# Hybrid attention and mLSTM step on 8 cores: the gates' product and the norms ahead of the last key group, the mask made on GpSimd, the first modulation block in two halves

**Trace summary.** The page is one execution under the profiler, slowest core; times in us unless marked ns, Lnnn a source line. Parts: engine busy times, 40 slices in busy tenths (PEclk is TensorE's granted clock), DMA queues, the critical chain, the costliest instruction groups (busy, mean ns, idle before and its releaser), DMA issues.

```text
span 749.4 us, 11320 instructions; the slowest of 8 cores (744.4 to 749.4 us)
## 1 busy us (share of the span) xinstructions
PE 689.4 (92%) x4349; PEld 495.2 (66%) x4349; DVE 550.7 (73%) x896; ACT 386.8 (52%) x524; POOL 94.9 (13%) x98
## 2 busy tenths in 40 slices
PE   4799999999999979898999899999999997989994
PEld 0488888888887835464665555569999744545662
DVE  0266665665667937988789988888999929879875
ACT  0230221230235625556577577667777735667772
POOL 2132202202204102301010000002222001000000
PEclk9799999999999988899999999999999999999998
DMA  7997999999998584788999899996778948999992
GB/s 232 334 310 240 315 336 298 325 330 301 331 332 227 175 243 123 241 248 273 284 296 307 283 309 307 303 293 184 240 234 232 278 153 242 288 327 338 330 326 86
DMA packets 57413, 203.41 MB, mean 271 GB/s; under 512 B 6888, under 2 KB 7144, under 8 KB 57160
## 3 DMA queue, kind: packets, MB, share of 16 engines
q1 hardware_dynamic: 55632, 195.92, 83.1%
q0 software_dynamic: 1728, 6.78, 3.3%
HBM read 200.90 MB, written 1.77 MB: 270 GB/s over the span
## 4 chain that ended last, share of the span: by engine, by line
PE 66%; DVE 15%; DMA 7%; ACT 7%; issue 5%; SPq 1%; POOLq 0%; ACTq 0%; POOL 0%; DVEq 0%
PE bank L565 65%; DVE w_lo L1293 8%; DMA raw<-w_own 5%; ACT w_hi L1053 4%; DMA wide_slots<-w_kv 2%; SPq L545 1%; PE bank L593 1%; ACT junk L1053 1%; DVE negM L1431 0%; DVE o_tmp L1735 0%; DVE o_tmp L1736 0%; ACT km_t L1053 0%; ACT e_att L1053 0%; DVE km_sel L1457 0%; DVE comb_p L1658 0%
## 5 line engine op out<-in xcount | busy, mean ns | idle before, releaser
L1053 ACT ACTIVATE w_hi<-raw 128x1024 fp32r<-128x1024 f32 (+1 forms) x259 | 264.2, 1030 | 197.8 <-PE bank L565 105.5
L1293 DVE TENSOR_TENSOR w_lo<-raw,w_hi 128x1024 fp32r<-128x1024 f32 (+1 forms) x259 | 305.3, 1202 | 45.6 <-ACT w_hi L1053 44.1
L565 PE MATMUL bank<-w_hi,own_hi 128*72 128x512 f32 x272 | 115.0, 423 | 7.0 <-DVE w_lo L1293 6.6
L565 PE MATMUL bank<-w_lo,own_hi 128*72 128x512 f32 x272 | 109.5, 403 | 0.0
L565 PE MATMUL bank<-w_hi,own_lo 128*72 128x512 f32 x272 | 108.9, 400 | 0.0
L565 PE MATMUL bank<-h_hi,w_hi 128*128 128x256 f32 x448 | 95.4, 294 | 3.0 <-DVE h_lo L1329 3.0
L565 PE MATMUL bank<-h_lo,w_hi 128*128 128x256 f32 x448 | 91.2, 285 | 0.0
L565 PE MATMUL bank<-h_hi,w_lo 128*128 128x256 f32 x448 | 91.2, 285 | 0.0
L565 PEld LDWEIGHTS bank<-h_hi,w_hi 128*128 128x128 f32 x448 | 70.4, 191 | 23.6 <-issue 23.3
L1362 DVE TENSOR_TENSOR ka_t<-ka_t,bank 128x256 f32<-128x256 f32 x112 | 42.7, 423 | 49.0 <-PE bank L565 49.0
L565 PEld LDWEIGHTS bank<-h_lo,w_hi 128*128 128x128 f32 x448 | 70.5, 190 | 0.0
(11 more groups left out here) (332 smaller groups left out, 1032.1 us busy)
## 6 DMA issues: line engine op xcount, KB each, us to landing
raw<-w_own SPq DMA_DIRECT2D x228, 512.0 KB, 5.9
raw<-w_ada SPq DMA_DIRECT2D x61, 512.0 KB, 10.3
wide_slots<-w_ada SPq DMA_DIRECT2D x35, 512.0 KB, 10.3
raw<-w_kv SPq DMA_DIRECT2D x15, 512.0 KB, 7.5
wide_slots<-w_kv SPq DMA_DIRECT2D x13, 512.0 KB, 7.7
x_n<-x_t SPq DMA_DIRECT2D x8, 520.0 KB, 8.9
raw<-x_tok SPq DMA_DIRECT2D x16, 256.0 KB, 5.1
wide_slots<-w_own SPq DMA_DIRECT2D x4, 512.0 KB, 7.9
```

The source lines that it names most:

```text
L565: return nc.tensor.matmul(out, lhsT, rhs, start=start, stop=stop, skip_group_check=True)
L1053: return nc.scalar.activation(out, in_, func, **kw)
L1293: V.tensor_tensor(w_lo[:, m % SPLIT, 0:n], raw_of("w", m)[0][:, 0:n], w_hi[:, m % SPLIT, 0:n], ALU.subtract).then_inc(lo_dve, 1)
```

**Old kernel.**

| what | before |
|---|---|
| median of 3 runs | 751.34 us (750.98 to 752.33) |
| the profiled execution | 751.17 us, span 749.4 us |
| spans of the 8 cores | 744.4 to 749.4 us |
| granted TensorE clock, mean of a core | 0.970 to 0.978 |
| busy share PE / DVE / ACT / POOL | 92% / 73% / 52% / 13% |
| 0 to 18 us | PE busy 8.38 us, 227 GB/s |
| 18 to 40 us | PE busy 16.22 us, clock 0.77, 324 GB/s |
| 80 to 120 us | PE busy 40.00 us, DVE 25.10 us, clock 1.00, DMA share 1.00, 322 GB/s |
| 240 to 252 us | PE busy 11.70 us, DVE 11.66 us |
| 268 to 272 us | PE busy 0.17 us, DMA share 0.99 |
| 272 to 280 us | PE busy 6.56 us, DVE 0.00 us, clock 0.61 |
| 300 to 340 us | PE busy 36.28 us, DVE 34.44 us, clock 0.93 |
| VectorE adding a part sum to a tile, 128x256 | 423 ns |
| load of the mask | 1480 KB, 12.3 us from issue to landing |
| matmuls of the mask | 20, first and last start 273.4 and 280.4 us |
| GpSimd multiplying 128x520 | 1125 ns |

**Task.**

```python
def sublayer(x, c, attend, C0, n0, m0, ...):
    mod = silu(c) @ w_ada + b_ada                    # D = 2048, w_ada is D x 3D
    shift, scale, gate = split(mod, 3)
    h = rmsnorm(x, norm_pre) * (1 + scale) + shift
    u = h @ w_in
    q_a, k_a, v_a, z_a, q_m, k_m, v_m, o_m, z_m, i_m, f_m, g_a, g_m = split_in(u)
    att = attend(q_a, k_a, v_a, lam)                 # 8 heads of 2 x 64, two softmaxes, ALiBi
    y_a = (rmsnorm(att) * (1 - lam_init) * silu(z_a)) @ w_br_a
    ig, lf = i_m + b_igate, log_sigmoid(f_m + b_fgate)
    hm, C1, n1, m1 = mlstm(q_m, k_m * DK_M ** -0.5, v_m, ig, lf, C0, n0, m0)   # sums of lf over time: cumsum
    y_m = (sigmoid(o_m) * rmsnorm(hm) * silu(z_m)) @ w_br_m
    y = (sigmoid(g_a) * y_a + sigmoid(g_m) * y_m) @ w_out
    return x + gate * rmsnorm(y, norm_post), k_a, v_a, C1, n1, m1
# 512 prompt rows, and 8 sample sequences of 8 rows with a paged cache of 256; all float32
```

**Change tried.** Four things are changed.

- The first modulation block (8 chunks) becomes two half blocks of 4 chunks, one for k tile 0 and one for k tile 1. K tile 0 is multiplied by itself first (14 tile products of half the length), then k tile 1 (14 more), then the 7 groups of two as before: 9 passes with 126 tile products, each added to SBUF by VectorE.
- The product for the gates, the square sums and the inverse norms stand in front of the last pass; its gates' sums are read by VectorE behind tile 1 of that pass.
- `own_hi` and `own_lo` are made within the last two tiles of the last pass, and the transposes of the keys and values are put in front of chunk 3 of the own weights.
- The mask is no longer loaded: GpSimd makes it with five comparisons of a row of positions (loaded, 2.3 KB, broadcast to 128 partitions) with a column of positions.

```diff
-RUNS = [(n, 2) for n in (1, 3, 5, 7)] + [(KV_TILES * g + t, 4) for g in range(1, GROUPS) for t in (2, 6, 11)]
+RUNS = [(n, 1) for n in (1, 3, 5, 7)] + [(KV_TILES + n, 2) for n in (2, 4, 6, 8)]
+RUNS += [(KV_TILES * (g + 1) + t, 4) for g in range(1, GROUPS) for t in (2, 6, 11)]
+def kts_of(n):
+    return (n // KV_TILES,) if n < 2 * KV_TILES else (2 * (n // KV_TILES) - 2, 2 * (n // KV_TILES) - 1)
-N_SQ = KV_TILES * (GROUPS - 1) + 1
+N_IF = KV_TILES * (PASSES - 1)
+N_OWN = TILES - 2
-_order = [(n - 20, ("ada", n)) for n in range(ADA_CH)] + [(-15.5, ("x", 0)), (-12.5, ("w", 0))]
+_order = [(n - 20, ("ada", n)) for n in range(4)] + [(-18.5, ("x", 0)), (-16.5, ("w", 0))]
...
 (TensorE)
+            def gate_products():
+                pe.wait_ge(c_d, 2)
+                pe.wait_ge(h_lo_made, KT)
+                pe.wait_ge(ka_sum, N_IF - 2)
+                for kt in range(KT):
+                    w = if_hl[:, kt * 16:kt * 16 + P]
+                    for n, h in enumerate((h_hi, h_lo)):
+                        mm(IF_BANKS[0][:, 0:HA_], w, h[:, kt, 0:HA_], kt == 0 and n == 0, kt == KT - 1 and n == 1)
+                        done = mm(IF_BANKS[1][:, 0:HE_], w, h[:, kt, HA_:TE], kt == 0 and n == 0, kt == KT - 1 and n == 1)
+                done.then_inc(if_ps, 1)
-            for r in range(ADA_CH):
+            for r in range(4):
                 ada_chunk(r)
             mod_columns(0)
             for n in range(TILES):
-                tile_product(*divmod(n, KV_TILES))
-                if n == N_SQ:
+                if n == N_IF:
+                    gate_products()
                     square_sums()
+                tile_product(n)
...
-            pe.wait_ge(c_d, 2)
-            pe.wait_ge(ka_sum, TILES - 1)
-            for kt in range(KT):
-                (the product for the gates, as above, into B0 and B1)
-            for j in range(2):
-                own_keys(j)
-            (the transposes of the values)
...
                     if b < 2:
-                        pe.wait_ge(gfi_evac, 1)
+                        pe.wait_ge(ka_sum, TILES)
                         pe.wait_ge(own_d, 1)
...
             def gate_rows():
                 pe.wait_ge(gate_d, 2)
-                pe.wait_ge(in_mask, 16)
+                pe.wait_ge(mask_set, 1)
...
             for s in range(OWN_CH):
+                if s == S_KEYS:
+                    for j in range(2):
+                        own_keys(j)
+                    value_rows()
 (ScalarE)
-            act.wait_ge(own_made, 1)
-            act.wait_ge(c_d, 2)
-            go(own_hi[:], own_t[:]).then_inc(own_a, 1)
+                if n == N_OWN:
+                    act.wait_ge(own_made, 1)
+                    act.wait_ge(c_d, 2)
+                    go(own_hi[:], own_t[:]).then_inc(own_a, 1)
 (VectorE, in the loop over tiles)
+                if n == N_IF + 1:
+                    dve.wait_ge(if_ps, 1)
+                    dve.wait_ge(rinv_ready, 1)
+                    V.tensor_tensor(gfi[:, 0:HA_], IF_BANKS[0][0:16, 0:HA_], rinv[0:16, 0:HA_], ALU.mult)
+                    V.tensor_tensor(gfi[:, HA_:TE], IF_BANKS[1][0:16, 0:HE_], rinv[0:16, HA_:TE], ALU.mult).then_inc(gfi_evac, 1)
                 if g + 1 == PASSES and t >= 4:
                     tile_scale(t - 4)
+                if n == N_OWN + 1:
+                    dve.wait_ge(own_a, 1)
+                    V.tensor_tensor(own_lo[:], own_t[:], own_hi[:], ALU.subtract).then_inc(own_d, 1)
 (GpSimd)
+            pool.dma_start(before[:], before_d.to_broadcast([P, T + NQ])).then_inc(in_before, 16)
...
-            pool.dma_start(mask[:], mask_d).then_inc(in_mask, 16)
+            for i in range(NT + 1):
+                done = G.tensor_scalar(mask[:, i, :], before[:], cc1("pos")[:, i:i + 1], None, ALU.is_ge if i < NT else ALU.is_le)
+            done.then_inc(mask_set, 1)
```

More of the change, by code:

```diff
@@ L101, in after @@
     return BLK_AT[[b for b, x in enumerate(BLOCKS) if x == kind][part] + 1]
-S_GATES, S_ROWS, S_D = 1, 5, 9
+S_GATES, S_KEYS, S_ROWS, S_D = 1, 3, 5, 9
 S_WK = S_D + 4
@@ L126, with step_of, step_end, pair_of @@
 GROUPS = ADA_SS
-TILES = GROUPS * KV_TILES
+STEPS = ADA_BLOCKS + 1
+PASSES = GROUPS + 1
+TILES = PASSES * KV_TILES
 XR = 4
-RUNS = [(n, 2) for n in (1, 3, 5, 7)] + [(KV_TILES * g + t, 4) for g in range(1, GROUPS) for t in (2, 6, 11)]
+RUNS = [(n, 1) for n in (1, 3, 5, 7)] + [(KV_TILES + n, 2) for n in (2, 4, 6, 8)]
+RUNS += [(KV_TILES * (g + 1) + t, 4) for g in range(1, GROUPS) for t in (2, 6, 11)]
+def step_of(c):
+    return c // 4 if c < ADA_CH else c // ADA_CH + 1
+def step_end(q):
+    return 4 * (q + 1) if q < 2 else ADA_CH * q
+def kts_of(n):
+    return (n // KV_TILES,) if n < 2 * KV_TILES else (2 * (n // KV_TILES) - 2, 2 * (n // KV_TILES) - 1)
+def pair_of(n):
+    return n if n < 2 * KV_TILES else 2 * (n - KV_TILES)
+def first_tile(m):
+    return 8 * m if m < 4 else 4 * m + KV_TILES
 ADA_BEHIND, ROWS_AT, COLUMNS_AT = {}, {}, {}
-_at = ADA_CH
+_at = 4
 for _n, _run in RUNS:
@@ L135 @@
     for _c in ADA_BEHIND[_n]:
-        if _c % ADA_CH == ADA_CH - 1:
-            ROWS_AT[_n], COLUMNS_AT[_n + (2 if _n < KV_TILES else 3)] = _c // ADA_CH, _c // ADA_CH
-N_SQ = KV_TILES * (GROUPS - 1) + 1
+        if _c + 1 == step_end(step_of(_c)):
+            ROWS_AT[_n], COLUMNS_AT[_n + 2] = step_of(_c), step_of(_c)
+HI_AT = {max(first_tile(m) - 8, 0): m for m in range(2, KV_CH + 2)}
+LO_AT = {first_tile(m) - 3: m for m in range(1, KV_CH + 1)}
+N_IF = KV_TILES * (PASSES - 1)
 T_INPUT = 10
-assert N_SQ > max(n for n in COLUMNS_AT if n < N_SQ + 2) and COLUMNS_AT[N_SQ - 1] == ADA_BLOCKS - 2
-_order = [(n - 20, ("ada", n)) for n in range(ADA_CH)] + [(-15.5, ("x", 0)), (-12.5, ("w", 0))]
+N_OWN = TILES - 2
+assert COLUMNS_AT[N_IF - 1] == STEPS - 2
+_order = [(n - 20, ("ada", n)) for n in range(4)] + [(-18.5, ("x", 0)), (-16.5, ("w", 0))]
 _order += [(n + i / 8, ("ada", c)) for n, run in ADA_BEHIND.items() for i, c in enumerate(run)]
-_order += [(4 * m - 4.5, ("w", m)) for m in range(1, KV_CH)] + [(KV_TILES * g - 8.5, ("x", g)) for g in range(1, GROUPS)]
+_order += [(first_tile(m) - 4.5, ("w", m)) for m in range(1, KV_CH)] + [(KV_TILES * (g + 1) - 8.5, ("x", g)) for g in range(1, GROUPS)]
 STREAM, X_AT = [], {}
@@ L178, in own_cols @@
     return ap.rearrange("p (j s) -> p j s", j=JB)[:, :, 0:JB]
-C1 = {"ident": (0, 128), "ifsel": (128, 8)}
-C1_N = 136
+C1 = {"ident": (0, 128), "ifsel": (128, 8), "pos": (136, NT + 1)}
+C1_N = 144
 C2, _at = {}, 0
@@ L213, in build @@
     const2 = dram("const2", [P, C2_N])
-    mask_d = dram("mask", [P, NT + 1, T + NQ])
+    before_d = dram("before", [1, T + NQ])
     prow = dram("prow", [P, 1], I32)
@@ L288, in build @@
         sq_x = sb("sq_x", "KV", [P, T])
+        before = sb("before", "KV", [P, T + NQ], off=at["KV"] - T)
         at["KV"] = at_x
@@ L328, in build @@
         at_mask = at["H"]
-        mask = sb("mask", "H", [P, NT + 1, T + NQ])
+        mask = sb("mask", "H", [P, NT + 1, T + NQ], off=at_mask + (NT + 1) * (T + NQ))
         at["H"] = at_mask
@@ L570, in ada_chunk @@
             def ada_chunk(n):
-                k, r = divmod(n, ADA_CH)
+                q = step_of(n)
                 slot, ready = raw_of("ada", n)
[L574 to L577, removed]
+                if n in (0, step_end(q - 1)):
+                    if q:
+                        pe.wait_ge(rows_ready, q)
+                    if q == STEPS - 1:
+                        pe.wait_ge(rinv_ready, 1)
                 pe.wait_ge(*ready)
-                for i in range(2):
-                    kt = 2 * r + i
+                per = 4 if q < 2 else 2
+                width = CHUNK // per
+                for i in range(per):
+                    kt = n % (KT // per) * per + i
                     g = 32 * (kt % 4)
-                    done = mm(B4[g:g + 32, :], cpad[:, kt, :], slot[:, i * BW:(i + 1) * BW], start=kt < 4, stop=kt >= KT - 4)
+                    done = mm(B4[g:g + 32, 0:width], cpad[:, kt, :], slot[:, i * width:(i + 1) * width], start=kt < 4, stop=kt >= KT - 4)
                 done.then_inc(ada_used, 1)
@@ L591, in mod_columns @@
                     pe.wait_ge(in_c1, 16)
-                for j in range(4):
+                for j in range(2 if k < 2 else 4):
                     done = nc.tensor.transpose(B5[:, j * P:(j + 1) * P], rows[:, j * P:(j + 1) * P], ident)
@@ L616, in square_sums, with tile_product @@
                 pe.wait_ge(sq_sum, KT - 1)
-                pe.wait_ge(rows_ready, ADA_BLOCKS - 1)
-                pe.wait_ge(mod_ready, ADA_BLOCKS - 1)
+                pe.wait_ge(rows_ready, STEPS - 1)
+                pe.wait_ge(mod_ready, STEPS - 1)
                 mm(B4[:, 0:HA_], ones[:], sq_acc[:, 0:HA_])
                 mm(B5[:, 0:HB_], ones[:], sq_acc[:, HA_:T]).then_inc(ssq_ps, 1)
[L622 to L628, removed]
+            def tile_product(n):
+                m = pair_of(n) // 8
+                if n == first_tile(m):
+                    wait_lo(m)
```

(143 more changed lines are left out.)

41 lines of the change are left out of this document (21 added, 20 removed).

**Outcome.** Slower: a run takes 3.1% more time than it did.

The changed kernel takes 776.22 us (median of five) against 752.33 for the kernel before: a ratio of 1.0307, 95% interval 1.0285 to 1.0328. It is slower by 3.1%. The forecast was 742 us.

A forecast was written before the change was run, and what follows sets the result against it. It took TensorE to wait for loads at the start, then be full until 225 us, with VectorE's splits setting the chain afterwards. Terms summed to minus 9 to 10, so 742 us, with 736.5 to 748.5 holding it 8 times in 10.

The forecast's parts named there:

- The start: First loads and tile products: four chunks less to load start products about 6.5 us earlier; net minus 2.5 to 3.
- the modulation's products: In the start: four chunks' products now lie in TensorE's full time and cost 2.8 us.
- VectorE's extra sums: In the start: 14 extra rounds cost VectorE 12 us, mostly taken by its idle time; 1 us allowed.
- way to the other side: Half-length tiles at VectorE's pace, loads behind, clock drop at the last group's end costing 8 us more: 755 us; slower 0.07.
- The wait for the mask and the clock: At gates' rows: mask made by GpSimd in about 6 us; minus 5.3 for the wait, some 3 for the clock.
- The norms: At the norms: TensorE's 1.71 us idle mostly goes, with the gates' product and two tiles to work on; minus 1.5.
- The end of the last group: Gates' product no longer covers it; own_lo and second weight split come later, idle grows from about 2 to 5 us; plus 3.

The follow-up runs named there:

- the tail alone: Changed kernel with the first modulation block undivided and 8 groups of two k tiles again, low parts four tiles ahead, all else kept: 753.29 us, 0.9959 times before.

**Why the prediction was wrong.**

**The main cause.** The forecast was 742 us; the kernel took 776.22, 3.1% more than before. At the first product for the own rows, where the streamed part ends, the changed kernel is 21.6 us late (279.3 against 257.7 us, medians over the cores). Two changes of order, neither named in the change's description, make two thirds of it (the single edits below ran on two chips where the kernel before took 757.62 and 758.15 us):

- *The gates' weights landed too late for the new start.* Their 64 KB load is issued in front of item 16 of the weight stream. In the kernel before it was issued at 22.1 us and landed at 35.2, and TensorE did not idle; in the changed one it stood behind a load that waited for a slot, was issued at 29.1 and landed at 35.9, while TensorE had reached the limit of its three PSUM pairs at 28.7 us and idled 7.5. With this load alone issued in front of item 9 the kernel took 768.23 us (1.0156 times before, 1.0113 to 1.0199), and the own rows began 8.3 us earlier.
- *The low part of each weight chunk was made one tile later.* It frees the slot for a load that ScalarE's `h_hi`, VectorE's `h_lo` and so the next pass wait for. VectorE's waits for `h_hi` between 60 and 240 us rose from 4.5 to 25.8 us on the slowest core (0.4 to 4.5 before and 18.7 to 25.8 after over the eight cores). With this one number put back the kernel took 771.46 us (1.0151 times before, 1.0100 to 1.0202), the waits fell to 5.7 us and the own rows began 8.3 us earlier. The same number changed the other way in the kernel before delayed its own rows by 11.0 us.

With both put right the kernel took 764.42 us (1.0053 times before, 1.0013 to 1.0094) and the own rows began 14.6 us earlier; with all cores at a granted clock of 0.96 or more it took 758.44 and 759.39 us, where the changed kernel took 775.13 to 776.22. The tail's changes alone, with the old start, took 753.29 us and began the own rows 1.6 us later. Their ratio of 0.9959 (0.9930 to 0.9988) is no gain: with all cores at 0.96 or more they took 751.6 to 755.0 us and the kernel before 751.0 to 753.8. What is left between these two, 264.7 against 259.3 us, is 5.4 us, which is put down to the split of the first block itself, as the two kernels otherwise differ only in the place of the gates' weights: 14.6 + 1.6 + 5.4 = 21.6.

**The start, forecast at minus 2.5 to 3.** The first product was to come 6.5 us earlier; it came 5.7 earlier (23.4 against 29.1). The step that failed is the next one, that the shift lasts since TensorE was full from there to 225 us. Full meant that at least two chains ended just in time, with no slack to be seen among TensorE's waits. One of them, that of the gates' weights, could be read before the change. The kernel before, the gates' weights (duration ns, first start us, and the waiting ahead of it):

```profile
L1053 ACT ACTIVATE if_hl<-if_raw x1: 309/309/309, 35.3 to 35.3; 128x128 fp32r<-128x128 f32 x1
...
ACT if_hl L1053: 5.4, 1
DMA if_raw<-w_if: 5.3, 1
```

They landed at 35.2 us, and VectorE's sums could start only at 35.9. TensorE had begun at 29.48 us, and three full-length tiles with the modulation's products between them carried it to 36.6 us without a wait. Products that begin 5 us earlier and are half as long use up the three PSUM pairs at 28.7 us. The forecast looked at TensorE's waits and the loads' share, not at what VectorE's first sum waited for.

**The split itself.** Even with both orders put right, the stretch of k tiles 0 and 1 took 38.2 us (23.4 to 61.6), against 27.7 (29.4 to 57.1) for the same tiles with the undivided block: 10.5 us more, of which the earlier start repays 6.0. In the traces of the slowest cores (39.6 against 28.0 us), start to start, the modulation's products in this stretch take 7.35 us against 3.98, so 3.4 more (forecast 2.8), and the tile products 8.1 more (forecast: 1 us for VectorE's extra sums). 2.5 us of these are TensorE's wait for VectorE at the hand-over to k tile 1, and 1.6 that at the next pass: k tile 1's `h` and the chain that makes it stand among sums that VectorE must do every 0.73 us. Behind the first of these waits this core also ran at half clock for 10.2 us (3.4 or 6.8 us on the other seven), against 5.0 us of this stretch in the other kernel. No run isolated these parts. The prediction's way to the other side had the half-length tiles waiting for VectorE and a drop of the clock at the end of the last group, and stopped at 755 us; neither of the two orders was in it.

**The wait for the mask and the clock, forecast at minus 5.3 and minus 3.** The wait did go: GpSimd's five comparisons took 1.76 to 2.28 us each (forecast about 6 us in all; they took 9.3, from 244.1 to 253.4 us with the tail alone) and were done 25 us ahead of their use. Yet with the tail alone, from the first own product to the end of the gates' rows, the kernel takes 22.3 us, as before (22.2). Three things ate it. First, 5.3 us was the wait of the slowest core; over the eight cores of the same execution TensorE idled 0.8 to 5.3 us in that stretch, median 2.7. Secondly, the transposes of the keys and values now lie in this stretch, with 1.2 to 1.5 us of TensorE. Thirdly, the clock: the product for the gates no longer fills the time in which the last sums are made. TensorE idles 3.4 us with the tail alone (4.6 us in the changed kernel), and then runs at half clock. In the changed kernel:

```profile
PE bank L602 <- DVE own_lo L1447: 4.6, 1, 4.6
```

```profile
282.00:296.00 14.00, 13.57 (x50) 9.91 (x51) 10.37 (x26) 8.90 (x15) 1.88 (x3) 0.53 0.46 150
```

Here the five chunks in front of the gates' rows run at a granted clock of 0.53, where in the kernel before that stretch (257 to 273 us) had 0.95 on the slowest core and 0.79 to 0.89 on the others. From the first own product to the gates' rows every core of the kernel before had 6.8 us at half clock; with the tail alone three cores have 6.3 to 6.8 us and five have 12.4 to 13.7. The low clock was not saved, and on most cores it doubled. The Trainium skill, page "TensorE: Matmul & The Clock Gate", section "HAM oscillation — how this bites in real kernels", says that a wait of TensorE for data costs a throttled stretch of the matmuls behind it as well; the trace agrees, with 3.4 us of idle and up to 13.7 us at half clock. The prediction named this drop only as its way to the other side.

**The norms, forecast at minus 1.5.** The 1.7 us idle is gone, but one of 1.6 us takes its place two tiles into the last pass, where TensorE waits for VectorE to read the gates' sums out of their PSUM pair (with the tail alone, its waits from 225 to 262 us):

```profile
PE bank L601 <- DVE gfi L1439: 1.6, 1, 1.6
```

Nothing is gained.

**The end of the last group, forecast at plus 3.** TensorE's idle there was to grow from about 2 to 5 us; with the tail alone it grew from 0.6 to 3.4. So the size of this term was right, from a wrong start. Norms and this together were to be plus 1.5 at the first own product, and with the tail alone it is 1.6 us later, but that agreement is luck: the norms gained 0.1 and not 1.5, and the transposes, 1.2 to 1.5 us, moved behind that point.

**What to carry to other kernels.**

- A full TensorE in a trace says that nothing ended late, not that there is slack. Before moving its start forward, look at what the reader of its PSUM banks waits for just before its first sum, and at the landing times of the small loads. They need not come earlier with the products: here the load landed at 35.2 us before and at 35.9 after, though the first product came 5.7 us earlier.
- In a ring of slots, the instruction that frees a slot sets the time of a later load. Moving it by one tile, without a change in any engine's work, cost 1.2 us in each of seven groups in one kernel and 1.6 us in another, because the engines run their programs in order and other work stood behind the chunk.
- A wait that is taken away gains little if the work that filled another gap is moved away with it: here the clock dropped at the new gap of 3.4 us. And a wait read off the slowest core may be the longest of eight: here it was 5.3 us, and the median 2.7.

**What the runs showed of the hardware.**

- A delay put into a stream that ran at a DMA share of 0.98 to 1.00 from 80 to 200 us did not grow and was not repaid in the stream: with the gates' weights late in the kernel before, the two cores at a granted clock of 0.969 and 0.977 were 8.1 us late at k tiles 2 and 3 and 8.3 us at 12 and 13.
- Half clock outlasts the idle that brings it: 3.4 us of idle at a hand-over, then 13.7 us in one piece at half clock on five cores, though TensorE was busy for 12.4 to 13.7 us of them. On the other three cores it was two pieces of 3.4 us (with the tail's changes alone).
- GpSimd comparing 128x592 float32 with a column took 1772 ns (median).
